# Hybrid decoder layer on eight cores: first two input rows loaded alone, loads dealt anew to two queues, high products first

**Profile.** One profiled execution on the slowest core, in us unless ns is written; L12 is line 12 of the kernel. 1 busy time (PEld: TensorE's weight loads), 2 busy tenths in 40 slices (PEclk: granted clock), 3 DMA queues, 4 the chain that ended last, 5 costly groups with the idle time before them and its releaser, 6 DMA issues.

```text
span 348.6 us, 7289 instructions; the slowest of 8 cores (342.0 to 348.6 us)
## 1 busy us (share of the span) xinstructions
PE 325.0 (93%) x3111; PEld 295.4 (85%) x3111; DVE 261.6 (75%) x436; ACT 210.4 (60%) x290; POOL 9.3 (3%) x11
## 2 busy tenths in 40 slices
PE   3999999979999999999899988989999999999991
PEld 3999999959999889977899977889978888888860
DVE  1859899958797679971758974668998888888733
ACT  3697240738553756273657864597976666666441
POOL 4000000050000000000000000000000000000000
PEclk9999899999999999999999999999999999999997
DMA  7999302383030752869376999199999999999000
GB/s 204 323 238 349 124 13 110 128 250 110 2 120 2 170 224 69 295 243 282 137 241 220 309 333 290 41 341 298 335 327 335 346 353 339 331 350 361 36 0 32
DMA packets 14152, 75.05 MB, mean 215 GB/s; under 512 B 3500, under 2 KB 3884, under 8 KB 5928
## 3 DMA queue, kind: packets, MB, share of 16 engines
q1 hardware_dynamic: 11232, 71.38, 61.2%
q10 hardware_dynamic: 2568, 2.16, 2.3%
q0 software_dynamic: 320, 1.05, 1.1%
HBM read 73.73 MB, written 0.85 MB: 214 GB/s over the span
## 4 chain that ended last, share of the span: by engine, by line
PE 74%; DVE 12%; ACT 6%; DMA 3%; issue 2%; another core or an unknown queue 2%; SPq 0%; DVEq 0%; ACTq 0%
PE pall L1321 15%; PE pall L1323 14%; PE pall L1322 14%; PE pall L1336 14%; DVE ring_lo L341 5%; DMA xn<-in_x_win 3%; PE pall L1351 3%; ACT w_hi L440 2%; PE pall L1368 1%; PE pall L1563 1%; PE pall L1598 1%; DVE y_tok L1216 1%; PE pall L1577 1%; PE pall L1537 1%
## 5 line engine op out<-in xcount | busy, mean ns | idle before, releaser
L341 DVE TENSOR_TENSOR ring_lo<-ring,w_hi 128x2048 fp32r<-128x2048 f32 x59 | 133.9, 2285 | 26.4 <-ACT w_hi L440 26.1
L440 ACT ACTIVATE w_hi<-ring 128x2048 fp32r<-128x2048 f32 x59 | 110.5, 1909 | 6.1 <-PE pall L1336 3.4
L1321 PE MATMUL pall<-w_hi,x_hi 128*68 128x256 f32 (+2 forms) x304 | 85.9, 283 | 1.8 <-DVE ring_lo L341 1.6
L1322 PE MATMUL pall<-ring_lo,x_hi 128*68 128x256 f32 (+2 forms) x304 | 85.1, 280 | 0.4 <-issue 0.4
L1323 PE MATMUL pall<-w_hi,x_lo 128*68 128x256 f32 (+2 forms) x304 | 85.4, 281 | 0.1
L1321 PEld LDWEIGHTS pall<-w_hi,x_hi 128*68 128x68 f32 (+2 forms) x304 | 44.4, 146 | 4.8 <-DVE ring_lo L341 2.1
L1322 PEld LDWEIGHTS pall<-ring_lo,x_hi 128*68 128x68 f32 (+2 forms) x304 | 44.3, 146 | 2.0 <-issue 0.6
L1323 PEld LDWEIGHTS pall<-w_hi,x_lo 128*68 128x68 f32 (+2 forms) x304 | 44.3, 146 | 1.0 <-issue 0.5
L774 ACT ACTIVATE sil<-pall,small 68x256 f32<-68x256 f32 x11 | 5.2, 469 | 26.2 <-PE pall L1323 26.2
L1336 PE MATMUL pall<-x_hi,w_hi 128*128 128x256 f32 x96 | 20.1, 292 | 0.0
L1336 PE MATMUL pall<-x_lo,w_hi 128*128 128x256 f32 x96 | 19.8, 288 | 0.0
(11 more groups left out here) (326 smaller groups left out, 629.2 us busy)
## 6 DMA issues: line engine op xcount, KB each, us to landing
ring<-in_w_units SPq DMA_DIRECT2D x61, 1024.0 KB, 13.5
xn<-in_x_win ACTq DMA_DIRECT2D x2, 516.0 KB, 7.6
xn<-in_x_win SPq DMA_DIRECT2D x2, 516.0 KB, 10.8
m_raw<-in_mem_win SPq DMA_DIRECT2D x1, 1024.0 KB, 25.6
mkT_s<-in_mem_k_cache SPq DMA_DIRECT2D x1, 1024.0 KB, 6.9
mv_s<-in_mem_v_cache SPq DMA_DIRECT2D x1, 1024.0 KB, 9.9
consts<-in_consts SPq DMA_DIRECT2D x1, 640.0 KB, 15.9
ring<-in_w_first SPq DMA_DIRECT2D x2, 256.0 KB, 8.4
```

What stands on the lines that cost most here:

```text
L341: e.tensor_tensor(ring_lo[r][:], ring[r][:], high(n)[:].bitcast(F32), ALU.subtract).then_inc(S("w_lo"), 1)
L440: e.activation(high(u)[:], ring[place[u]][:], ACT.Copy).then_inc(S("w_hi_ready"), 1)
L1321: mm(out, x_h, wh[:, cols], start=first, stop=False)
L1322: mm(out, x_h, wl[:, cols], start=False, stop=False)
```

**Old kernel.**

| what | value |
|---|---|
| time, median of 3 runs | 350.01 us (349.45 to 351.27) |
| profiled execution: its own time | 350.44 us |
| profiled execution: span of the slowest core (core 5) | 348.6 us |
| spans of the eight cores | 342.0 to 348.6 us |
| busy: TensorE products, VectorE, ScalarE | 93%, 75%, 60% of the span |
| chain that ended last: PE, DVE, ACT, DMA | 74%, 12%, 6%, 3% |
| median span, cores 0 to 3 and cores 4 to 7 | 343.9, 347.3 us |
| mean granted clock, cores 0 to 7 | 0.993, 0.990, 0.995, 0.990, 0.994, 0.989, 0.995, 0.988 |
| DMA over the span | 75.05 MB, mean 215 GB/s |
| longest wait of TensorE | 5.4 us at the start, for the parameters (`first`) |

**Computes.**

```python
def rms_norm(x, g):
    xf = x.astype(jnp.float32)
    xf = xf * lax.rsqrt(jnp.mean(jnp.square(xf), axis=-1, keepdims=True) + RMS_EPS)
    return (xf * g.astype(jnp.float32)).astype(x.dtype)

def project_mixer(hn, w_in):
    b, t, _ = hn.shape
    proj = hn @ w_in                       # hn = rms_norm(y, g_mix_pre)
    q, k, v, u = jnp.split(proj, [ATTN_WIDTH, 2 * ATTN_WIDTH, 3 * ATTN_WIDTH], axis=-1)
    ...
    return q, k, v, u
...
        ssm_yp, rp, ip = s5_mix(up, zeros, zeros, *ssm_p)
        y_p = y_p + rms_norm(merge_groups(att_p, ssm_yp, w_glu[l], g_ssm_out[l], w_out[l]), g_mix_post[l])
...
        y_p = y_p + rms_norm(mem_attend(hp, mkp, mvp, w_mq[l], w_mo[l]), g_mem_post[l])
...
        y_p = y_p + rms_norm(swiglu(hp, w_gate[l], w_up[l], w_down[l]), g_ffn_post[l])
```

**Modification.** The first pair of input rows is loaded as two single rows by ScalarE's queue; the second of them counts on the semaphore `g_in`, whose later targets rise by 16. ScalarE's queue then carries pair 1, piece 2 and pair 3, SyncE's queue the parameters, pieces 0 and 1, pair 2 and piece 3. ScalarE and VectorE treat row 0 ahead of piece 0. In the first projection each row now does its high by high products for both `m`, then low by high, then high by low, each kind with its own wait. Five idle products stand for ten.

```diff
@@ -348,6 +348,9 @@
         return (bank(7)[:, 0:2 * P].rearrange("p (j h t) -> p j h t", j=2, h=MH)[:, :, :, 32 - DT:32],
                 dst[:, :, OWN:T].rearrange("p (h j) t -> p j h t", h=MH))
 
+    def load_row(e, j, name):
+        e.dma_start(xn[:, j, :], A["x_win"][0][:, j, :]).then_inc(S(name), 16)
+
     def load_x(e, k):
         e.dma_start(xn[:, 2 * k:2 * k + 2, :], A["x_win"][k]).then_inc(S(f"x_in{k}"), 16)
 
@@ -372,9 +375,9 @@
 
         e.dma_start(first[:], A["first"]).then_inc(S("par_in"), 16)
         load_piece(e, 0)
-        load_x(e, 1)
-        load_piece(e, 2)
-        load_x(e, 3)
+        load_piece(e, 1)
+        load_x(e, 2)
+        load_piece(e, 3)
         load_unit(1)
         e.dma_start(consts[:], A["consts"]).then_inc(S("const_in"), 16)
         load_unit(2)
@@ -445,7 +448,7 @@
 
         def x_high(k):
 
-            e.wait_ge(S(f"x_in{k // 2}"), 16)
+            e.wait_ge(S("g_in" if k == 1 else f"x_in{k // 2}"), 16)
             e.activation(x_hi[:, k, :], xn[:, k, :], ACT.Copy, scale=par[:, G_MIX_PRE + k:G_MIX_PRE + k + 1]).then_inc(S("x_hi"), 1)
 
         def piece_high(n, c):
@@ -456,13 +459,17 @@
             e.wait_ge(S("x_lo"), k + 1)
             e.activation(x_sq[:, k, :], xn[:, k, :], ACT.Square).then_inc(S("x_sq"), 1)
 
-        load_x(e, 0)
-        load_piece(e, 1)
-        load_x(e, 2)
-        load_piece(e, 3)
+        load_row(e, 0, "x_in0")
+        load_row(e, 1, "g_in")
+        load_x(e, 1)
+        load_piece(e, 2)
+        load_x(e, 3)
         e.wait_ge(S("par_in"), 16)
         e.activation(sp[:, 1], par[:, LOG_DT:LOG_DT + CT_N], ACT.Exp).then_inc(S("p_funcs"), 1)
-        for k in range(KT):
+        x_high(0)
+        piece_high(0, 0)
+        x_high(1)
+        for k in range(2, KT):
             if k % 2 == 0:
                 piece_high(0, k // 2)
             x_high(k)
@@ -854,7 +861,10 @@
                 .then_inc(S("w_lo"), 1)
 
         e.wait_ge(S("par_in"), 16)
-        for k in range(KT):
+        x_low(0)
+        piece_low(0, 0)
+        x_low(1)
+        for k in range(2, KT):
             if k % 2 == 0:
                 piece_low(0, k // 2)
             x_low(k)
@@ -1202,7 +1212,7 @@
         def residual(i, srcs, ready, counts, new):
 
             halves = [slice(512 * a, 512 * a + 512) for a in range(2)]
-            e.wait_ge(S("g_in"), 48 if i == 2 else 32)
+            e.wait_ge(S("g_in"), 64 if i == 2 else 48)
             for a in range(2):
                 e.wait_ge(S(ready), counts[a])
                 e.wait_ge(S("n_ss"), 4 * i + a + 1)
@@ -1338,19 +1348,25 @@
 
         def first_features():
 
-            w = high(0), ring_lo[place[0]]
+            wh, wl = high(0), ring_lo[place[0]]
             for k in range(KT):
-                e.wait_ge(S("x_lo"), k + 1)
-                if k % 2 == 0:
-                    e.wait_ge(*low_ready(0, k // 2))
-                for m in range(2):
-                    outs, xs = window(U_BANK[m])
-                    cols = slice(k * 256 + m * P, k * 256 + (m + 1) * P)
-                    for wt, part, s_, t_ in ((w[0], 0, True, False), (w[0], 1, False, False), (w[1], 0, False, True)):
+                for wt, part in ((wh, 0), (wh, 1), (wl, 0)):
+                    if part:
+                        e.wait_ge(S("x_lo"), k + 1)
+                    elif wt is wl:
+                        if k % 2 == 0:
+                            e.wait_ge(*low_ready(0, k // 2))
+                    else:
+                        e.wait_ge(S("x_hi"), k + 1)
+                        if k % 2 == 0:
+                            e.wait_ge(S("w_hi_ready"), parts_done(0, k // 2))
+                    for m in range(2):
+                        outs, xs = window(U_BANK[m])
+                        cols = slice(k * 256 + m * P, k * 256 + (m + 1) * P)
                         for out, x in zip(outs, xs):
-                            ins = mm(out, wt[:, cols], x[part][:, k, :], start=k == 0 and s_, stop=k == KT - 1 and t_)
-                    if k == KT - 1:
-                        ins.then_inc(S("u_full"), 1)
+                            ins = mm(out, wt[:, cols], x[part][:, k, :], start=k == 0 and wt is wh and not part, stop=k == KT - 1 and wt is wl)
+                        if k == KT - 1 and wt is wl:
+                            ins.then_inc(S("u_full"), 1)
 
         def window(b):
             return (bank(b)[:, 256:512], bank(b + 1)[:, 0:260]), ((x_hi[:, :, H0], x_lo[:, :, H0]), (x_hi[:, :, H1], x_lo[:, :, H1]))
@@ -1390,7 +1406,7 @@
                 mm(bank(b)[:, 0:P], ones[:], ones[:], start=True, stop=True)
 
         e.wait_ge(S("par_in"), 16)
-        keep_busy(7, 10)
+        keep_busy(7, 5)
 
         first_features()
         for t in range(2, SF):
```

**Predicted.** TensorE was taken to bound the kernel, its start set by the ten idle products. An earlier start gave 1.3 us and the clock nothing: 350.0 - 1.3 = 348.7 us, range 347.2 to 350.5.

**Effect.** The kernel needs nearly the same time, 0.41% more.

| | before | after |
|---|---|---|
| time, median of 21 runs | 349.61 us | 351.25 us |
| ratio | | 1.0041 (95%: 1.0025 to 1.0056) |
| profiled execution: its own time, span | 350.44, 348.6 us | 349.85, 348.0 us (core 3) |
| span of the slowest core, median of 20 executions (before: those timed beside the first experiments) | 347.80 us | 349.40 us |
| granted clock, mean of all cores in the same executions | 0.9920 | 0.9900 |

The forecast was 348.7 us. The changed kernel's profiled execution is one of its quickest, so it can't show the loss as a difference of spans; it shows what goes on at the start. One remark on numbers further down: in the last two rounds of experiments, on two other chips, pairs of cores ran long stretches at a granted clock of 0.81 in most executions, of the kernel before too, so from those I take mainly the records of the first 60 us.

A forecast was written before the change was run, and what follows sets the result against it.

The forecast's parts named there:

- The ten idle products only set the start: Kernel start: ten idle products, from 5.45 us and 4.63 us long, set the first real product's start at 9.73 us.
- Rows 0 and 1 hold 2.9 us of products, so TensorE now waits about 1 us for row 2: First projection: TensorE finishes rows 0 and 1 early, then a new gap of about 1 us before row 2.
- The forecast start near 6.9 us: First real product on TensorE, after the first weight piece lands near 6.3 us: 2.8 us earlier than before.
- The clock counts nothing: Second term, half-clock stretches after the tiny sums: escape for the slow cores unlikely, so counted as nothing.
- Rows 2 and 3 of the input land near 9.5 us: Input loads at the start: landing moves from 11.44 to near 9.5 us, at roughly 300 GB/s with 0.53 MB less ahead.
- not 2.1: End of the first projection: forecast about 2.1 us earlier, not all of it surviving to the end.
- The tiny sums will wait for VectorE: Window's sums of squares on TensorE: reached near 28.3, waiting until about 29.0 us, leaving 1.4 us of gain.
- The gain: Whole kernel: 1.3 us less than 350.0 us; chance of faster by over 0.5% 0.38, within 0.5% 0.56.
- The way to slower that I named: New gaps bring second and third half-clock stretches of 3.4 us, each costing 1.7: 352.1 us; slower by over 0.5%, chance 0.06.

The follow-up runs named there:

- the first experiments: Changed kernel with ten idle products, 349.87 us; kernel before with five, 353.71 us; kernel before with the new loads and splits alone, 349.36 us.
- the last two rounds of experiments: Kernel before with five idle products started late, 357.74 and 361.79 us; twelve tiny sums spread out, in the kernel before (ratio 0.9971) and changed kernel (1.0346).
- spread sums: Twelve tiny sums of squares issued one ahead of every second real product late in unit 1's second part: kernel before, ratio 0.9971; changed kernel, 1.0346.

**Why the prediction was wrong.**

The main cause of the slowdown is the halving of the idle products. The changed kernel with ten of them again takes 349.87 us against 349.93 before (ratio 0.9985, 0.9964 to 1.0007); the kernel before with five of them and nothing else takes 353.71 us (ratio 1.0103, 1.0074 to 1.0131), timed in the same set. So the part that I had booked as a pure wait did work that the kernel needs.

**"The ten idle products only set the start": this is the step that failed.** Their end did hold up the first real product: over eight cores it moved from 10.05 to 7.79 us, of the 2.8 us forecast 2.3. But they are also what brings TensorE's clock up. Before, they ran almost straight into the real products (a pause of 0.2 us on the mean), and the full clock came at 10.32 us on the mean, 0.3 us behind the first real product. With five, the last one starts near 6.9 us, the parts of row 0 come near 7.8, and in between TensorE stands for 0.8 us on the mean, up to 1.4 (pauses run from the start of the last idle record to that of the first real one, less the 0.07 us between them where there is no pause). After the pause the clock rises later, at 10.88 us on the mean and at up to 13.4. One core ran real products for 5.9 us at half pace, four in 0.86 us where 0.47 is the full pace. The Trainium skill, TensorE: Matmul & The Clock Gate, Part 1: The HAM clock gate, says of the gate that "the default state is throttled, and activity releases the throttle"; the trace agrees, with 0.86 and 0.47 us for the same four products on the two sides of the rise. The trace of before had rows for this. At the start 20 records of idle products take 4.63 us, 0.23 each; near 244 us, in the chain of core 5, eight of the same take 0.12 each:

```profile
243.97 0.94 PE pall L1390 x8
```

I took the granted clock of 1.00 beside the first at its word.

**"Rows 0 and 1 hold 2.9 us of products, so TensorE now waits about 1 us for row 2": failed with it.** The 2.9 us are 24 products at the full clock. From the first of them to the first of row 2 the changed kernel took 4.6 us on the mean of the cores (3.4 before), and of that it waited 0.2 us for row 2; four of eight cores did not wait at all. So 1.2 of the 2.3 us were gone before row 2. With ten idle products again, the two cores whose clock rose earliest (6.8 and 7.7 us) did wait for row 2, by 1.4 and 1.2 us. The forecast start near 6.9 us was too early by its own rows as well: the parameters at 5.45 and half of 4.63 us of idle products give 7.8 for the end of the idle products alone. The measured 7.79 includes parameters that land 0.9 us earlier (5.69 to 4.79) and the pause.

It is the pause that delays the rise, and not the number alone. Counted from the first idle product, the full clock came after 4.3 to 4.8 us on the mean in six executions where the idle products led into the real ones with at most 0.3 us of pause: ten idle products with old or new loads or with spread sums, and five that were started late. A seventh such, ten idle products with spread sums, had 5.4 us. It came after 6.1 us with a pause of 0.8 us (the changed kernel), after 7.0 and 7.4 us with 1.0 and 1.1 us (two executions of the changed kernel with its sums spread), and after 8.8 us with 2.1 us (the old one with five). Core by core it is plainer: on the 38 cores with a pause under 0.1 us the rise came after 3.1 to 6.2 us, with five idle products as with ten; on the 20 cores with a pause of over 1.0 us it came after 6.9 to 10.4 us. Between the two it lies anywhere from 3.0 to 9.1 us.

**"The clock counts nothing": failed with it.** In one set of runs, five idle products for ten in the kernel before raised what a core loses in the recorded half-clock stretches ((1 - granted clock) x span, mean of all cores, of 20 and of 4 executions) from 2.76 to 3.96 us, and that kernel was 2.0 us behind by 60 us (60.48 to 62.49). For the changed kernel, timed in another set, the figure is 3.45 us, and 3.00 with ten idle products again. The loss of the slowest core doesn't follow the time: 3.27 us before, 4.30 in the changed kernel, but 3.91 with ten idle products again, which is no slower than before.

How the changed kernel comes to its loss is therefore open. Its profiled execution, one of its quickest, doesn't show it: the first projection ends at 21.42 us and the transposes start at 60.36, against 21.40 and 60.39 with ten idle products again, so there the earlier start pays for the half pace. I expected extra stretches after the tiny sums near 34 us, where 6 of 8 cores show one against 4 before; but with ten idle products 6 and 7 of 8 have it too, at the time of before. Single ones were seen near 160 us, on one core of an execution, with five idle products and with ten, and every core runs its last few microseconds at the half clock. That the halving costs is shown; in which stretches of the slower executions it does is not.

**"Rows 2 and 3 of the input land near 9.5 us": failed.** ScalarE got them at 11.26 us on the mean, 0.55 earlier than before (11.81) and not 1.9. I had reckoned with a fixed rate of 300 GB/s and with 0.53 MB less ahead of them, which no run tests. With this and the half pace the first projection ends 0.66 us earlier (22.08 to 21.42), not 2.1. Restoring the idle products leaves that end at 21.40 in one execution; with the new loads alone it is 21.72, so the gain belongs to loads and product order.

**"The tiny sums will wait for VectorE": hardly.** On the slowest core of the profiled execution TensorE waits there until 30.05 us, since unit 1 still comes after 18 us, but only for 0.13 us, and five of eight cores don't wait. The tiny sums start 0.55 us earlier than before (30.64 to 30.09 on the mean), not 1.4. By 60 us the changed kernel leads by 0.12 us on the mean of cores.

**The gain was put too high.** I forecast 1.3 us in all; the new loads alone measure 0.998 (0.9958 to 1.0001), and the new loads and order together 0.9985: 0.5 to 0.7 us, with nothing at all not excluded. Five idle products for ten then cost the changed kernel the difference of 1.0041 and 0.9985, some 2.0 us, taken over two sets of runs.

The way to slower that I named, new gaps that bring a second and third half-clock stretch, gave 352.1 us, and 351.25 was measured. That is near by luck: it sought the cause in the wait for row 2, which was 0.2 us, and in later stretches, which the kernel with ten idle products has in the same number near 34 us, at the time of before. The start wasn't in it.

**What to carry to other kernels.**

Idle products at a kernel's start have two jobs, to fill the time and to bring the clock up; shorten them only so far that they still run straight into the first real product. Check it by the pace of equal products on both sides, not by the granted clock, which reads 1.00 before its first record. And where several cores share the end, look at the slowest core over many executions: here the profiled execution of the slower kernel had the shorter span.

**What the runs showed of the hardware that I had not expected.**

- A pause of 0.8 us between idle and real products moved the full clock from 4.6 to 6.1 us after the first product, and one of 2.1 us to 8.8 us (means of eight cores; first product is the first idle one). No core with a pause of over 1.0 us had it before 6.9 us, and none with a pause under 0.1 us after 6.2 us.
- Five idle products fewer cost 1.03% of a 350 us kernel (0.74 to 1.31%). The Trainium skill, TensorE: Matmul & The Clock Gate, Part 1: The HAM clock gate, puts the penalty of the ramp under 1% of a typical kernel's span; the interval here lies on both sides of that.
- Twelve tiny products (two columns each) run together in 2.2 us are followed by 3.4 us at the half clock on 35 of 56 cores (seven executions), although TensorE counts as fully busy (2.20 of 2.20 us on core 5 before); the same products spread among large ones brought none on 32 cores.
- A pair of input rows asked for right behind two single rows on the same queue came only 0.55 us earlier, though 0.53 MB less lay ahead of it by my count, which no run tests.
